# Top-k scores kept in SBUF instead of a DRAM scratch, and the first tile's expert selection split by halves of the heads

## The chip, the cores and the metric

One core of a Trainium2 chip. The metric is the device time of one execution in microseconds; the kernel before has a median of 4454.07 us in three runs (4450.77 to 4454.44).

## The reference, cut to what matters

One decoder layer for 1024 prompt positions and 8 sample sequences of 4 new positions each: differential attention and a gated MLP, mixed and added to x, then PEER, a layer of 16384 single-row experts. Only PEER and the score products ahead of it are touched:

```python
q = (xb @ w_q).reshape(blk, PEER_HEADS, 2, PEER_DHALF)           # 8 heads, 2 halves of 128
s = jnp.einsum('thpd,hpkd->thpk', q, subkeys)                    # 128 scores for each half
s1, i1 = lax.top_k(s[:, :, 0], PEER_TOPK)                        # 16 of each half
s2, i2 = lax.top_k(s[:, :, 1], PEER_TOPK)
cand = (s1[..., :, None] + s2[..., None, :]).reshape(blk, PEER_HEADS, 256)
top_s, sel = lax.top_k(cand, PEER_TOPK)                          # 16 of the 256 sums
idx = jnp.take_along_axis(cidx, sel, axis=-1)                    # 128 experts a token
g = jax.nn.softmax(top_s, axis=-1)
a = jnp.einsum('td,thkd->thk', xb, u_tab[idx])                   # gathered rows of 1024
wgt = g * jax.nn.gelu(a)
y = jnp.einsum('thk,thkd->td', wgt, v_tab[idx])
```

## The kernel before, in words

Tokens lie in nine tiles: 0 to 7 of 128 prompt tokens, tile 8 with the 32 sample tokens. A first phase makes the projections `z`. The second, `tail_phase`, is the one changed; each engine runs its own instruction stream in order, and streams meet only at semaphores. It has a front and a main loop.

The front (`FRONT`, L572) is a list of steps that every engine walks: attention of tiles 0 to 3 (`att`, 39 steps), then `mix` 0 (35 steps: output products, x2, h2, and in steps 24 to 32 the query products and scores of tiles 0 and 1). Between these 74 main steps `spread` places the 44 steps of `satt`, attention of the sample tokens over the paged cache, 64 MB of keys and 64 MB of values that POOL loads page by page into rings (`k_pair`, `v_page`). A query block of 256 columns and its scores are two steps of PE: `product` (L1203, matmul on L1223 for these blocks) and `half_scores` (L1227), in the order W12, W13, S0, W14, S1, ... W19, S6, S7. Before block j `product` waits for the semaphore of its weight slot, L1206, which counts, for query blocks, the load of the weights and of the block's sub-keys (L651). SP issues both in `w_load` (L859): three weight slots (`WR`), four sub-key buffers (`KR`); sub-keys of block c go out when the scores of block c - KR are done. ACT copies the queries (two buffers) and then the scores of both tiles out of PSUM into `scores_out`; SP stores them to the DRAM scratch `sc`.

Then comes the selection of tile 0 on DVE, 81 steps of `select` (L2013): SP reads the tile's scores back (`load_scores`, L954), DVE finds the top 16 of 16 halves, adds candidates, finds the top 16 of 8 heads, and turns places into expert numbers (`pick`, `experts`) and gates. With `s_idx` POOL starts the gathers.

The main loop goes over tiles t = 0 to 8 and over 128 slots a tile; four slots are a tick. In slot s DVE takes the dot product of all tokens with the s-th gathered row of u (`dot`, L2041); POOL issues one gather of u (`u_rows`, 128 rows of 4 KB, ring of 8) for tile t and one of v (`v_rows`, ring of 8, 20 at the end) for tile t - 1; PE adds four v rows a tick (`add_rows`, L1386). Beside the dots DVE does one step a slot of the selection of tile t + 1, from slot 36 on (`S0`), or, for tiles in `LATE`, two steps a slot from slot 84 on (`S1`). The remaining work is placed by a timetable written out by hand (`BACK`): mix 1 (tiles 2, 3) in ticks 0 to 41, attention of tiles 4 to 7 with mix 2 in 41 to 116, mix 3 in 116 to 168, mix 4 (tile 8) in 168 to 220. Each of these mixes has the same eight query blocks and scores.

## Time and profile before

| | us |
|---|---|
| median of the timed runs | 4454.07 |
| lowest, highest | 4450.77, 4454.44 |
| span of the profiled execution | 4438.0 |
| first phase and its end, about | 0 to 570 |
| front, about | 570 to 1131 |
| selection of tile 0 | 1141 to 1193 |
| gathers | 1194 to 4415 |

| engine | busy us | share of the span |
|---|---|---|
| PE | 2948.6 | 66% |
| DVE | 2540.2 | 57% |
| ACT | 583.0 | 13% |
| POOL | 2630.9 | 59% |
| DMA queue of POOL, 1272 MB | | 72.4% |
| DMA queue of SP, 287 MB | | 16.8% |

The profiled execution's time outside of its span is not recorded; its span is 16.1 us below the median. Shares of the whole span mix stages with different limits, so the stages are read one by one: busy time of an engine in a window, the share in which the 16 DMA engines were busy (it can come out a little above 1), and, in the timelines, the idle time ahead of an instruction with what released it. Some tiles share memory and show under another's name: `h_rows` is also the sample attention's output, `u_rows` and `v_rows` also hold cached keys and values, `scratch_h` and `scratch_x` are the DRAM copies of h2 and x2.

### The profile page before, as it was taken

To read this page: it belongs to the slowest core of one execution; us is meant where nothing else is said; L and a number is where in the kernel's file an instruction comes from. 1 tells how busy PE (TensorE), PEld (TensorE's weight loads), DVE (VectorE), ACT (ScalarE), POOL (GpSimd) and SP (SyncE) were. 2 spreads that over 40 slices of the span, in tenths; PEclk is the share of its full clock that TensorE was granted. 3 is DMA by queue.
4 is the path that set the end of the run, shared out by engine and by line. 5 is a ranking of instruction groups with operands and counts; after the bars stand their busy time and mean duration, and the time that the engine had idled before them with its cause. 6 is when DMAs were issued, how large, how long until landed. Compare 5 with 4: busy or idle time off the path is not lost.

```text
span 4438.0 us, 47427 instructions
## 1 busy us (share of the span) xinstructions
PE 2948.6 (66%) x16977; PEld 1816.4 (41%) x16977; DVE 2540.2 (57%) x5637; ACT 583.0 (13%) x1210; POOL 2630.9 (59%) x2513
## 2 busy tenths in 40 slices
PE   5999888689497768858776577756544345333355
PEld 3767556477376534425554355433211112000011
DVE  4568544211699479956744385565467457567411
ACT  2111233201020123421100011001000000000000
POOL 3232523322165677766666577666677677777675
PEclk8999988789698879878888798887766666566566
DMA  6543389997499999999999999999999999999999
GB/s 252 185 146 123 118 279 346 373 343 267 171 406 383 386 406 375 358 391 420 420 408 419 418 421 404 421 420 415 402 375 411 391 412 419 404 420 419 364 417 356
DMA packets 469940, 1582.51 MB, mean 357 GB/s; under 512 B 51782, under 2 KB 109607, under 8 KB 446604
## 3 DMA queue, kind: packets, MB, share of 16 engines
q0 software_dynamic: 351376, 1271.99, 72.4%
q1 hardware_dynamic: 115452, 286.53, 16.8%
q10 hardware_dynamic: 2880, 20.97, 1.3%
q8 instruction: 137, 2.24, 0.2%
q14 instruction: 95, 0.78, 0.0%
HBM read 1523.62 MB, written 55.80 MB: 356 GB/s over the span
## 4 chain that ended last, share of the span: by engine, by line
POOL 28%; DMA 20%; PE 19%; issue 11%; DVE 7%; POOLq 1%; ACT 1%; SPq 0%; DVEq 0%; ACTq 0%
DMA v_rows<-in_peer_v,expertsT 15%; POOL u_rows L1021 13%; POOL v_rows L1035 12%; PE ps_bank L1217 6%; PE ps_y L1386 5%; POOL v_rows_extra L1035 3%; DVE u_rows L2047 2%; DMA u_rows<-in_peer_u,experts 2%; PE ps_bank L1223 2%; DMA v_rows<-in_cache_v 2%; PE ps_bank L1138 1%; PE ps_y L1344 1%; PE ps_bank L1141 1%; DVE neg_max L1639 1%; PE ps_y L1303 1%
## 5 line engine op out<-in xcount | busy, mean ns | idle before, releaser
L2047 DVE CUSTOM_DVE_ANT_0 u_rows<-u_rows,h_rows 128x1024 f32<-128x1024 f32 x1056 | 1290.9, 1224 | 1135.3 <-DMA u_rows<-in_peer_u,experts 962.3
L1021 POOL DMA_INDIRECT u_rows<-in_peer_u,experts x1024 | 1103.8, 1078 | 463.0 <-issue 295.2
L1386 PE MATMUL ps_y<-v_rows,w_columns 128*32 128x512 f32 x3552 | 664.0, 884 | 949.7 <-DMA v_rows<-in_peer_v,expertsT 903.5
L1035 POOL DMA_INDIRECT v_rows<-in_peer_v,expertsT x888 | 954.6, 1075 | 514.6 <-PE ps_y L1386 270.3
L1386 PEld LDWEIGHTS ps_y<-v_rows,w_columns 128*32 128x32 f32 x3552 | 135.1, 140 | 1333.8 <-issue 1331.3
L1217 PE MATMUL ps_bank<-weights,turned_a 128*128 128x256 f32 (+1 forms) x2688 | 614.3, 389 | 19.9 <-DVE u_then_b L1740 10.5
L1217 PEld LDWEIGHTS ps_bank<-weights,turned_a 128*128 128x128 f32 (+1 forms) x2688 | 508.6, 191 | 159.4 <-issue 82.3
L1386 PE MATMUL ps_y<-v_rows_extra,w_columns 128*32 128x512 f32 x672 | 146.0, 1017 | 189.1 <-DMA v_rows_extra<-in_peer_v,expertsT 188.2
L287 PE MATMUL ps_z<-w_in_high,hT_high 128*128 128x512 f32 (+1 forms) x624 | 252.2, 404 | 27.1 <-ACTq L368 12.2
L1223 PE MATMUL ps_bank<-turned_a,weights 128*128 128x256 f32 (+1 forms) x1280 | 268.0, 369 | 0.9 <-ACT turned_a L1409 0.9
L1223 PEld LDWEIGHTS ps_bank<-turned_a,weights 128*128 128x128 f32 x1280 | 229.3, 198 | 62.9 <-issue 37.0
L237 POOL CAST w_in_high<-w_in_buf 128x4096 fp32r<-128x4096 f32 x14 | 50.7, 3619 | 336.0 <-PE ps_z L287 256.4
L287 PE MATMUL ps_z<-w_in_high,hT_low 128*128 128x512 f32 (+1 forms) x624 | 248.4, 398 | 0.0
L287 PE MATMUL ps_z<-w_in_low,hT_high 128*128 128x512 f32 (+1 forms) x624 | 247.8, 397 | 0.0
L1035 POOL DMA_INDIRECT v_rows_extra<-in_peer_v,expertsT x168 | 163.7, 975 | 51.2 <-issue 48.1
L1577 ACT ACTIVATE gelu_now<-a_now 128x16 f32<-128x16 f32 x66 | 14.2, 215 | 1317.0 <-DVE a_now L2047 1316.8
L1056 POOL DMA_DIRECT2D v_rows<-in_cache_v x128 | 67.6, 528 | 191.9 <-issue 190.6
L1138 PE MATMUL ps_bank<-kT,qT 64*128 64x512 f32 (+3 forms) x384 | 173.4, 559 | 11.5 <-DVE att_rows L1677 5.5
L1049 POOL DMA_DIRECT2D u_rows<-in_cache_kT x128 | 67.9, 530 | 152.9 <-issue 150.2
L1386 PEld LDWEIGHTS ps_y<-v_rows_extra,w_columns 128*32 128x32 f32 x672 | 28.5, 153 | 304.2 <-issue 304.2
L1441 ACT ACTIVATE prob<-ps_bank,exp_bias 128x512 f32<-128x512 f32 (+2 forms) x192 | 110.3, 578 | 268.7 <-DVE exp_bias L1645 193.3
L287 PEld LDWEIGHTS ps_z<-w_in_high,hT_high 128*128 128x128 f32 (+1 forms) x624 | 110.0, 176 | 77.8 <-ACTq L368 16.8
(262 smaller groups left out, 3753.5 us busy)
## 6 DMA issues: line engine op xcount, KB each, us to landing
u_rows<-in_cache_kT POOLq DMA_DIRECT2D x128, 512.0 KB, 6.1
v_rows<-in_cache_v POOLq DMA_DIRECT2D x128, 512.0 KB, 6.4
weights<-in_w_gates SPq DMA_DIRECT2D x48, 1024.0 KB, 8.2
weights<-in_peer_w_q SPq DMA_DIRECT2D x40, 1024.0 KB, 7.8
w_in_buf<-in_w_in POOLq DMA_DIRECT2D x14, 2048.0 KB, 9.8
weights<-in_w_att_out SPq DMA_DIRECT2D x20, 1024.0 KB, 8.1
weights<-in_w_gm_out SPq DMA_DIRECT2D x20, 1024.0 KB, 7.8
weights<-in_w_out SPq DMA_DIRECT2D x20, 1024.0 KB, 8.1
```

The costliest lines, as they stand in the source:

```text
L237: nc.gpsimd.tensor_copy(w[0][:, n % 2], w_raw[:]).then_inc(s_high, 1)
L287: last = nc.tensor.matmul(ps_z[0:r, n % RING, :], hT[lhs][:, k, t * P:t * P + r], w[rhs][:, b, k, :], start=k == 0 and (lhs, rhs) == (0, 0 ...
L1021: pool.indirect_dma_start(ur[:, slot, :], None, g.peer_u, bass.IndirectOffsetOnAxis(ap=col, axis=0)).then_inc(s_ur[slot], 16)
L1035: pool.indirect_dma_start((vx if other else vr)[:, slot, :], None, g.peer_v, bass.IndirectOffsetOnAxis(ap=idxT[:, t % 3, k:k + 1], axis=0) ...
L1049: pool.dma_start(skT[:, n % KP, e], g.cache_kT[bass.ds(page, 1)].rearrange("a p h c -> (a p) h c")).then_inc(s_sk[n % KP], 16)
L1056: pool.dma_start(svr[:, n % VP, :], g.cache_vp[bass.ds(page, 1)].rearrange("a p c -> (a p) c")).then_inc(s_svp[n % VP], 16)
L1138: last = nc.tensor.matmul(dst[:, 0:wd], qT[half, par, i * P:(i + 1) * P], kT[half, par, c * CB:c * CB + wd], start=True, stop=not edge)
L1217: last = nc.tensor.matmul(dst[0:r, i * QB:(i + 1) * QB], lT[:, k, i * P:i * P + r], wr[:, slot, k, :], start=k == 0, stop=k == KD - 1)
L1223: last = nc.tensor.matmul(dst[:, jj * QB:jj * QB + n], wr[:, slot, k, jj * P:(jj + 1) * P], A[:, k, 0:n], start=k == 0, stop=k == KD - 1)
L1386: last = nc.tensor.matmul(ps_y[32 * j:32 * (j + 1), b:b + CB], wcol[:, base:base + 32], (vx if four[j][0] else vr)[:, four[j][1], b:b + CB ...
L1441: takes(nc.scalar.activation(prob[:, m, c * CB:c * CB + wd], bank(("s", p, n, m, c))[:, 0:wd], ACT.Exp, bias=nbias[:, b, m:m + 1], scale=S ...
L2047: nc.vector.tensor_tensor_reduce(ur[:, slot, :], ur[:, slot, :], hrow[:, t % 2, :], 1.0, 0.0, ALU.mult, ALU.add, a[:, s:s + 1]).then_inc(s ...
```

## The change

Scores no longer go through DRAM. ACT copies each block's scores from PSUM into the selection's own buffer, one for even tiles (`scores`) and a new one for odd tiles (`scores_odd`). `scores_out`, half of `queryT` and two of the four sub-key buffers are gone. For mixes 1 to 4 ACT waits, before it writes the first scores, until the selection of the pair before has its expert numbers. DVE waits for the copy of a head's scores where it waited for the read.

In the front, sample attention is spread over the first 63 main steps and ends ahead of the query blocks of mix 0. Selection of tile 0 is `select_first(half, i)`, 50 steps for four heads each: steps 0 to 47 of the first half run in the front and give the first 64 experts; its gates are made in slots 8 and 9 of tile 0, and the second half runs one step a slot in slots 2 to 51. POOL's first 64 gathers wait for the first half, the next for the second. `turn_experts(0)` moves to tick 20. Tile 0 joins `LATE`. iota and gate2 are loaded at the start of the phase; h2 and x2 of the first tiles after step 25 of mix 0.

```diff
-    KR = 4
+    KR = 2
     TPT = P // TICK
-    FRONT = spread(every("att", 0) + every("mix", 0), every("satt", 0))
+    MIXED = att_steps(0) + 24
+    MAIN = every("att", 0) + every("mix", 0)
+    FRONT = spread(MAIN[0:MIXED], every("satt", 0)) + MAIN[MIXED:]
...
-    LATE = (3,)
+    LATE = (0, 3)
...
-            ("queryT", [P, 2, 2, QB]), ("scores_out", [P, 2, 2, QB]))
+            ("queryT", [P, 2, QB]), ("scores_odd", [P, HP * NKEYS]))
+        def scores_of(f):
+            return prob_sample[0][:, 0:HP * NKEYS] if f % 2 == 0 else sc_odd[:]
...
-                    if 26 <= k < 34:
-                        b = k - 26
-                        taken(sp, ("S", m, b))
-                        for i, t in enumerate(tl):
-                            r = rows(t)
-                            sp.dma_start(g.sc[t * P:t * P + r, b * QB:(b + 1) * QB], so[0:r, b % 2, i, :]).then_inc(s_sst[b % 2], 16)
...
-                load_scores(0)
+                    if (kind, k) == ("mix", 25):
+                        filled(sp, ("so", 4 * NSEQ - 1))
+                        for b in range(2):
+                            sp.wait_ge(s_sst2[b], 16 * H * NSEQ // 2)
+                        load_h2(0)
+                        load_h2(1)
+                        sp.dma_start(xy[:], g.x2[0:P, :]).then_inc(s_x, 16)
...
-                    if s == 0:
+                    if n == 0:
+                        pool.wait_ge(s_fh, FH_EXPERTS)
+                    elif s == (SLOTS // 2 if t == 0 else 0):
                         pool.wait_ge(s_idx if t < PT else s_pk, t + 1 if t < PT else 2 * QS)
...
-                turn_experts(0)
...
+                        if t == 0 and tick == 20:
+                            turn_experts(0)
...
-                        if b >= 2:
-                            filled(act, ("S", m, b - 2))
-                        copy(qTs[:, b % 2, :, 0:n], bank(("W", m, 12 + b)).rearrange("p (j n) -> p j n", j=2)[:, :, 0:n], ("W", m, 12 + b))
+                        if b >= 1:
+                            filled(act, ("S", m, b - 1))
+                        copy(qTs[:, :, 0:n], bank(("W", m, 12 + b)).rearrange("p (j n) -> p j n", j=2)[:, :, 0:n], ("W", m, 12 + b))
...
+                        if b == 0 and m == 0:
+                            filled(act, ("sb", NSEQ - 2))
+                        if b == 0 and m > 0:
+                            act.wait_ge(s_idf, tl[-1] - 1)
                         filled(act, ("S", m, b))
...
+                        for i, t in enumerate(tl):
+                            r = rows(t)
+                            last = nc.scalar.activation(scores_of(t)[0:r, b * QB:(b + 1) * QB], bank(("S", m, b))[0:r, i * QB:(i + 1) * QB],
+                                                        ACT.Copy)
+                        takes(last, ("S", m, b))
...
+                def select_first(half, i):
+                    lo, h0, n = half * HP // 2, half * PH // 2, PH // 2
+                    if i < 22:
+                        (halves_even, halves_odd)[i % 2](0, lo + i // 2, lo, lo + HP // 2)
+                    elif i == 22:
+                        floats(0, lo, lo + HP // 2)
+                        candidates(0, half)
+                    elif i < 37:
+                        (sums_even, sums_odd)[(i - 23) % 2](0, h0 + (i - 23) // 2, h0, h0 + n)
...
-                for i in range(STEPS):
-                    select(0, i)
-                turned_experts(0)
+                for i in range(48):
+                    select_first(0, i)
...
+                        if t == 0 and s in (8, 9):
+                            select_first(0, 40 + s)
+                        if t == 0 and 2 <= s < 52:
+                            select_first(1, s - 2)
+                        if t == 0 and s == 83:
+                            turned_experts(0)
```

## Rows read from the trace of the kernel before

**Rows 1.** Page section 4 (chain by engine); DMA view, issues of score copies, sub-keys.

```profile
POOL 28%; DMA 20%; PE 19%; issue 11%; DVE 7%; POOLq 1%; ACT 1%; SPq 0%; DVEq 0%; ACTq 0%
...
scratch_scores<-scores_out SPq DMA_DIRECT2D x64, 128.0 KB, 6.8
...
scores<-scratch_scores SPq DMA_DIRECT2D x8, 1024.0 KB, 12.9
...
subkeys<-in_peer_subkeysT SPq DMA_DIRECT2D x40, 128.0 KB, 8.7
```

**Rows 2.** Windows of 100 us: each engine's busy time, granted clock, DMA share, GB/s.

```profile
1100.00:1200.00 100.00, 36.99 (x251) 32.31 (x250) 53.79 (x221) 10.64 (x16) 9.03 (x13) 0.67 0.34 125
...
2400.00:2500.00 100.00, 83.84 (x448) 60.87 (x448) 39.66 (x66) 9.79 (x19) 66.13 (x64) 0.93 1.03 418
```

**Rows 3.** Timeline of PE: start, us, line, tile, count, [idle before <-releaser].

```profile
1058.74 8.43 PE L1223 MATMUL ps_bank<-turned_a,weights 128*128 128x256 f32 x32
...
1121.67 7.07 PE L1223 MATMUL ps_bank<-turned_a,weights 128*128 128x256 f32 x32
...
1128.58 2.01 PE L1233 MATMUL ps_bank<-subkeys,queryT 128*128 128x128 f32 x16
```

**Rows 4.** Timelines of DVE and POOL around tile 0's selection, same columns.

```profile
1141.35 0.49 DVE L1892 MAX8 half_top<-scores 128x8 f32<-128x128 f32 x2 [34.82 <-DMA gate<-scratch_mod]
...
1162.64 0.75 DVE L1927 MAX8 best<-scores 128x8 f32<-128x256 f32 x2
...
1177.44 0.17 DVE L1948 COPY best_first<-best 128x8 f32<-128x8 f32 x1
...
1189.91 2.34 DVE L1986 TENSOR_REDUCE best_key<-scores_rest 128x64 f32<-128x1024 f32 x2
...
1193.75 1.03 POOL L1021 DMA_INDIRECT u_rows<-in_peer_u,experts  x1 [82.93 <-DVE experts L1999]
```

**Rows 5.** Windows of the front's two stages; value pages loaded after 1058.7.

```profile
655.00:890.00 235.00, 181.13 (x2354) 124.53 (x2350) 81.27 (x241) 64.79 (x144) 90.49 (x174) 0.83 0.94 353
...
890.00:1058.00 168.00, 147.63 (x1558) 121.84 (x1554) 30.87 (x73) 21.00 (x36) 44.94 (x86) 0.90 0.86 323
...
L1056 POOL DMA_DIRECT2D v_rows<-in_cache_v x10: 527/527/551, 1062.1 to 1090.0; - x10
```

**Rows 6.** Tile 0's stretch: its window and its end on DVE.

```profile
1198.00:1469.00 271.00, 220.54 (x1025) 193.39 (x1024) 238.34 (x558) 40.95 (x65) 162.62 (x132) 0.91 0.98 385
...
1469.23 0.29 DVE L2039 CAST expertsT<-ps_turned 128x128 uint32<-128x128 f32 x1 [3.67 <-PE ps_turned L1363]
```

**Rows 7.** Timelines of SP and PE: loads and start of mix 1.

```profile
1137.63 0.44 SPq L888 DMA_DIRECT2D turned_b<-scratch_h  x1
...
1197.46 42.91 PE L1217 MATMUL ps_bank<-weights,turned_a 128*128 128x256 f32 x189 [0.88 <-ACT turned_a L1409]
```

**Rows 8.** Timeline of SP: loads of one query block and one sub-key pair.

```profile
1476.13 0.33 SPq L865 DMA_DIRECT2D weights<-in_peer_w_q  x1
...
1477.02 0.33 SPq L869 DMA_DIRECT2D subkeys<-in_peer_subkeysT  x1
```

**Rows 9.** By line: L952 in the gathers, L936 with idle DMA; landing times.

```profile
L952 SPq DMA_DIRECT2D h_rows<-scratch_h x4: 303/421/422, 3833.6 to 3834.9; - x4
...
DMA to landing us min/median/max: 5.4/6.7/7.7
...
L936 SPq DMA_DIRECT2D scratch_scores<-scores_out x6: 320/432/707, 1122.5 to 1131.9; - x6
...
DMA to landing us min/median/max: 1.9/2.0/2.3
```

**Rows 10.** PE's lines in score stages of mix 1, 3, 4.

```profile
L1386 PE MATMUL ps_y<-v_rows,w_columns 128*32 128x512 f32 x108 | 17.7, 782 | 16.7 <-DMA v_rows<-in_peer_v,expertsT 16.7
...
L1386 PE MATMUL ps_y<-v_rows,w_columns 128*32 128x512 f32 x100 | 16.0, 760 | 19.1 <-DVE y_gated L2065 9.8 <-DMA v_rows<-in_peer_v,expertsT 9.1
...
L1386 PE MATMUL ps_y<-v_rows,w_columns 128*32 128x512 f32 x168 | 38.6, 1056 | 44.8 <-DMA v_rows<-in_peer_v,expertsT 44.8
```

More of the change, by code:

```diff
@@ L684, in tail_phase @@
         prob_sample = [sb(n, [P, HP * NKEYS + NDEC]) for n in ("scores", "scores_rest")]
-        sc, rest = [n[:, 0:HP * NKEYS].rearrange("p (n c) -> p n c", c=NKEYS) for n in prob_sample]
-        q = prob_sample[0][:, 0:HP * NKEYS]
+        rest = prob_sample[1][:, 0:HP * NKEYS].rearrange("p (n c) -> p n c", c=NKEYS)
         top = sb("half_top", [P, HP, TOPK])
@@ L759, in tail_phase @@
         s_w8 = [g.sem(f"m_weights{n}") for n in range(WR)]
-        s_sst = [g.sem(f"m_scores_stored{n}") for n in range(2)]
         s_sqa, s_hss, s_hsd, s_hrs, s_an, s_a, s_m, s_x2, s_ms, s_sx, s_rx, s_hn, s_h2 = [g.sem("m_" + n) for n in (
@@ L823, in qk_load @@
                         sp.wait_ge(s_xst, 16 * 2 * tiles_of(p)[0])
-                        for b in range(2):
-                            sp.wait_ge(s_sst[b], 16 * 4 * tiles_of(p)[0])
+                        filled(sp, ("S", tiles_of(p)[0] // 2 - 1, PH - 1))
                     if h >= 2:
@@ L882, in mix @@
                         if m > 0:
-                            for b in range(2):
-                                sp.wait_ge(s_sst[b], 16 * 4 * 2 * m)
+                            filled(sp, ("S", m - 1, PH - 1))
                         for i, t in enumerate(tl):
@@ L1029, in v_rows @@
                     if n == VLAST + RV:
-                        for b in range(2):
-                            pool.wait_ge(s_sst[b], 16 * 4 * TILES)
+                        filled(pool, ("S", len(PAIRS_MIX) - 1, PH - 1))
                         pool.wait_ge(s_xst, 16 * 2 * TILES)
@@ L1572, in gate_exp, with first_gate_exp @@
                     nc.scalar.activation(best[0:r], best[0:r], ACT.Exp).then_inc(s_ex, 1)
+                def first_gate_exp(half):
+                    hs = slice(half * PH // 2, (half + 1) * PH // 2)
+                    act.wait_ge(*((s_fh, FH_DIFFERENCE), (s_df, 1))[half])
+                    nc.scalar.activation(best[:, hs], best[:, hs], ACT.Exp).then_inc((s_exh, s_ex)[half], 1)
                 def gelu(t, c):
```

157 lines of the change are left out of this document (92 added, 65 removed).

## The prediction

> **What bounds the kernel now.** The page's chain by engine comes first: no engine leads, POOL and DMA together have about half, and POOL's part is the issue of gathers [rows 1]. The windows then show two regimes. From about 1200 us to the end the DMA engines are full: 418 GB/s at a share of 1.03 in a typical stretch, with PE at 84% and DVE at 40% [rows 2]. Ahead of it lies a hole: in 1100 to 1200 us the DMA share is 0.34 [rows 2]. The timelines say what the hole is. PE starts the first of mix 0's eight query blocks at 1058.74 and ends the last scores at 1130.6 [rows 3]; DVE then sits 34.82 us idle and starts the selection of tile 0 at 1141.35, and POOL, idle for 82.93 us, issues the first gather at 1193.75 [rows 4]. (The 34.82 us are put down to the gate load, which is queued just behind the read of the scores on SP and landed last.) So the change is worth what three stretches say: the hole, tile 0 behind it, and the full stretch with its bytes.
>
> The profiled execution has a span of 4438.0 us; the median of the timed runs is 4454.07 us, 16.1 us more for start and end. I make the sum on the span and carry the difference over to the median.
>
> **1. The front: -53 us.** Three things shift the first gather. First, sample attention's steps go into the first 63 main steps where they had 74, so more of the cache must come by query block 0. Only 10 of 128 value pages come after 1058.7, 5.2 MB [rows 5]; at 418 GB/s [rows 2] that is 13 us. But in the attention steps (655 to 890 us) the DMA share is 0.94 already and PE is idle for 54 of 235 us [rows 5]. At their end, 39 main steps, satt stands at step 39 x 44/63 = 27 where it stood at 23; a step loads four key and four value pages of 512 KB, so 17 MB more must have come: 40 us, of which the unused 6% of 235 us cover 14. About 26 us late there. The mix steps behind them give some back: four key steps of 1.9 us are off PE, 8 us, and about half of PE's idle 20 us in 890 to 1058 [rows 5], when the cache is asked for less. So query block 0 starts at 1058.7 + 9 = 1068 (bounds 0 and +25).
>
> Second, from there to the selection's end. Five query blocks (8.43, then 7.07 us each) and four score steps at 1.0 [rows 3] make 41 us to the fourth head's scores. Here the change hides a new wait: `w_load` puts a block's sub-keys on the same semaphore that `product` waits on, and with KR = 2 the sub-keys of block c are issued only after the scores of c-2, which stand directly ahead of query block c on PE. With four buffers there were two blocks between. So blocks 2, 3 and 4 each wait for a load that has just been issued: 0.5 us of issue and 2.0 us landing while DMA is idle [rows 9], 8 us for three. ACT's copies, 0.8. Then DVE: by then all but two key halves are done (4 us), the candidates 1.4, four of eight heads' sums 8 (eight took 1162.64 to 1177.44), places 1.2, six of twelve picks at 1.17 (two took 2.34) 7, indices and POOL's start 1.4 [rows 4]. In sum 41 + 8 + 0.8 + 23 = 73 us, where it was 1193.75 - 1058.74 = 135. The first gather is issued at 1068 + 73 = 1141: 53 us earlier (bounds 30 and 65). The score stores, the read and the loads of iota and gate2 that stood in the hole are gone from it.
>
> **2. Tile 0: +22 us.** The second half's selection is not saved, it moves between tile 0's row products. From 1141.35 to POOL's start at 1193.75 a selection takes 52 us [rows 4]; half of it and the first half's gates are 27 us more on DVE, which already has 238 of 271 us there [rows 6]. Cover is the idle 33 us. I let 5 of the 27 go into waits for the first rows and the rest lengthen the tile. Bounds: +10, if most of the idle time takes it; +45, if none does and mix 1 comes late as well. For that speak two things. LATE now has tile 0, so selection 1 runs two steps a slot in slots 84 to 124, and tile 1's first gather waits for slot 123 while gathers of tile 0 run dry. And mix 1's loads, which SP issued at 1137.6 in the hole, 60 us ahead of their use at 1197.46 [rows 7], now follow the last scores of mix 0 (about 1068 + 83) and meet gathers, so PE starts mix 1 some 20 us later relative to the first gather than before.
>
> **3. Bytes: -30 us.** 64 stores of 128 KB and 8 reads of 1 MB [rows 1] are 8.4 MB each way. Tiles 2 to 7's fall into the full stretch: 12.6 MB at 418 GB/s [rows 2], 30 us. Bounds -12 (reads alone, and not all of them bind) and -34 (with the sample tile and tile 1's read).
>
> **4. The score stages of mix 1 to 4: +39 us.** The same wait on sub-keys stands here with gathers running: six blocks of eight in each mix. Today a sub-key load follows its block's weights by 0.9 us [rows 8] and lands in 8.7 us [rows 1]; alone it should be quicker. Nearest in size and state are four 128 KB loads among the gathers, 5.4 to 7.7 us; the other end is 2.0 with DMA idle [rows 9]. I take 6.0 + 0.5 for issue: 6 x 6.5 = 39 us on PE in a mix. What hides it: PE's own waits for gathered rows, 16.7 us in mix 1 and 44.8 in mix 4 [rows 10], and the ring of eight value rows, whose landing goes on for about 10 us when PE stops. That leaves 13 us for each of mixes 1 to 3 and nothing for mix 4. In line behind the waiting PE are the `add_rows` of gathered values; POOL then waits for their slots, and the gathers of u behind them in its order. Bounds 0 (landing 2.0: 6 x 2.5 = 15 is hidden) and +90 (7.7 and no ring: 6 x 7.7 - 16 = 30 for three mixes).
>
> One query buffer in place of two costs about 1 us a mix behind the last block; ACT's copies into two tiles are two instructions of about 0.4 us for one of 0.60; its wait for the previous pair's indices ends ticks earlier in the timetable. SP waits from mix step 20 for the first scores and stores x2 and h2 after that; nobody needs them before the next tile. I set these at 0 to +5, taken as 0.
>
> Of the wait's price the Trainium skill says otherwise: "DMA: Bandwidth & Descriptors", section "Anatomy of one DMA", gives a transfer (of GpSimd's queue) about 2.0 us fixed plus its bytes at 436 GB/s, 2.3 us for these 128 KB (an estimate by that page). By it the fourth term would be 0 and the sum 39 us lower. The idle-queue landing of 2.0 us agrees; the 5.4 to 7.7 us among gathers [rows 9] do not, and I go by them.
>
> **Sum.** -53 + 22 - 30 + 39 = -22: span 4416, median 4432 us.
>
> **The rivals.** *Waits covered (0.20).* The sub-key waits vanish in PE's waits for rows and DVE takes the second half into idle time: 4454 - 53 + 12 - 30 = 4383. For it: PE is not the bound in the full stretch [rows 2].
> *The sub-key wait decides (0.18), slower.* Six waits a mix at 7.7 us, with no help from the ring, are 30 us over PE's idle time in three mixes and 2 us in the fourth: +92 for +39, so 4432 + 53 = 4485. It turns the sum to a loss from a landing at which the term reaches 61 us, 20 a mix: about 6 us without the ring, 7.7 with it. "Double-buffer for performance" in the Trainium skill, "Trainium Kernel Development and Optimization", section "Best Practices", is a rule beside it: there are still two buffers, but no work between the release and the next need.
> *Tile 0 gives it all back (0.17).* DVE with 265 of 271 us of work, late loads and a starved start of tile 1 cost +45 for +22: 4455, no change.
> *Forecast as summed (0.45),* 4410 to 4452.
>
> **How the numbers follow.** A measurement of this kernel can tell 0.2%, 9 us, from no change: 4445 to 4463. Faster: 0.40 of the forecast, 0.20 and 0.02 of the third rival, 0.62. Same: 0.05 and 0.11, 0.16. Slower: 0.18 and 0.04, 0.22. The range 4380 to 4480 leaves out the lower part of the first rival and more than half of the second.
>
> **What would show it.** The first gather's issue near 1141 us; tile 0's expertsT of tile 1 about 293 us behind the first product; no scratch_scores queue; query blocks of PE (the L1223 line) preceded by idle time named after subkeys, 2 to 3 us in the front, 5 to 8 in mix 1 to 3; DMA share below 0.97 in those stages. If those waits are under 3 us or the share stays at 1.02, my fourth term is wrong and the time goes to the first rival; a first gather behind 1170 would make the first term wrong.

## The result, and the profile after

The changed kernel has a median of 4480.43 us in four runs (4472.94 to 4483.52) beside 4454.25 for the kernel before: ratio 1.0053, 95% interval [1.0038, 1.0068], so it is slower by half a per cent. On another chip the ratio was 1.0096 [1.0073, 1.0119] (e9 below). Its profiled execution has a span of 4480.8 us and a time of 4482.64. Start and end are thus some 2 us here, as in every later run; the 16 us that the prediction took for them were mostly the profiled execution of before lying that far below its median. The timed runs of one kernel lie 5 to 38 us apart, so below I go by stages for causes and by ratios for worth. A stage of one profiled execution has scatter too: e6, e13 and e17 are one kernel, and their tiles 1 to 6 took 2364.0, 2363.9 and 2378.0 us.

The chain by engine and the groups that carry the new wait (busy us, mean ns, idle time before and its releaser):

```profile
POOL 27%; PE 22%; DMA 20%; issue 11%; DVE 6%; POOLq 1%; ACT 0%; SPq 0%; DVEq 0%; ACTq 0%
...
L1217 PE MATMUL ps_bank<-turned_a,weights 128*128 128x256 f32 (+1 forms) x1280 | 301.0, 400 | 60.8 <-DMA subkeys<-in_peer_subkeysT 59.0
```

PE has gained three points of the chain, DVE lost one [rows 1]; the queues of the score copies are gone, and 59 us of PE's idle time are new, named after the sub-keys. The front on PE's, DVE's and POOL's timelines (start, us, line, tile, idle before):

```profile
1100.22 3.68 PE L1177 MATMUL ps_bank<-ident,mixed 128*128 128x128 f32 x16 [11.10 <-DVE mixed L1802]
1104.78 14.05 PE L1217 MATMUL ps_bank<-turned_a,weights 128*128 128x256 f32 x64 [0.88 <-ACT turned_a L1404]
1121.86 7.17 PE L1217 MATMUL ps_bank<-turned_a,weights 128*128 128x256 f32 x32 [2.14 <-DMA subkeys<-in_peer_subkeysT]
1132.41 7.17 PE L1217 MATMUL ps_bank<-turned_a,weights 128*128 128x256 f32 x32 [2.49 <-DMA subkeys<-in_peer_subkeysT]
...
1173.31 7.17 PE L1217 MATMUL ps_bank<-turned_a,weights 128*128 128x256 f32 x32 [2.09 <-DMA subkeys<-in_peer_subkeysT]
...
1197.92 3.64 PE L1177 MATMUL ps_bank<-ident,turned_b 128*128 128x128 f32 x16 [14.64 <-DMA mixed<-scratch_att]
1202.45 57.62 PE L1211 MATMUL ps_bank<-weights,turned_a 128*128 128x256 f32 x256 [0.89 <-ACT turned_a L1404]
...
1121.10 0.49 DVE L1900 MAX8 half_top<-scores 128x8 f32<-128x128 f32 x2 [20.93 <-ACT scores_odd L1538]
...
1174.99 1.03 POOL L1016 DMA_INDIRECT u_rows<-in_peer_u,experts  x1 [88.19 <-DVE experts L2078]
...
1486.01 0.28 DVE L2096 CAST expertsT<-ps_turned 128x128 uint32<-128x128 f32 x1
```

Query block 0 starts 46 us later than before [rows 3], the first gather is only 19 us earlier [rows 4], and tile 0 ends 17 us later [rows 6]. Below, the score stage of a mix is the stretch with its query blocks and scores. The windows (us, each engine's busy time, granted clock, DMA share, GB/s) of the two parts of the front, of tile 0, and of the stretches with the score stages of mix 1 and 2, after and then before:

```profile
655.00:900.00 245.00, 193.51 (x2513) 133.90 (x2512) 81.37 (x254) 67.03 (x159) 97.32 (x186) 0.87 0.95 353
900.00:1105.00 205.00, 163.47 (x1703) 133.95 (x1703) 42.42 (x97) 26.71 (x44) 52.48 (x101) 0.86 0.75 279
...
1175.00:1486.00 311.00, 232.17 (x1089) 203.32 (x1088) 265.17 (x675) 49.91 (x80) 146.85 (x131) 0.87 0.89 340
...
1440.00:1640.00 200.00, 114.45 (x534) 77.48 (x534) 105.78 (x207) 24.81 (x58) 109.46 (x101) 0.75 0.83 317
2400.00:2600.00 200.00, 117.91 (x579) 76.45 (x578) 78.12 (x131) 17.74 (x42) 123.68 (x114) 0.78 0.96 381
```

```profile
1440.00:1640.00 200.00, 131.94 (x651) 83.08 (x651) 117.49 (x265) 37.13 (x81) 139.21 (x124) 0.80 1.01 396
2400.00:2600.00 200.00, 130.13 (x680) 86.05 (x684) 93.80 (x242) 14.16 (x28) 131.05 (x128) 0.83 1.03 419
```

The attention part takes the DMA engines as full as before but lasts longer [rows 5]; the mix part behind it leaves a quarter of them idle; tile 0 is 311 us with DVE busy for 265 of them [rows 6]; and the DMA share of the stretch of mix 2 fell from 1.03 to 0.96, that of mix 1 from 1.01 to 0.83.

### The profile page after: what moved, and what is told of

Its sections match the earlier page's. It is cut to its first block, busy times and chain, and to the rows that moved or that the text cites. A ratio compares the mean times of both kernels' runs of the same rounds, so it can differ in the third digit from the quotient of the medians.

```text
span 4480.8 us, 47361 instructions
## 1 busy us (share of the span) xinstructions
PE 2996.1 (67%) x16977; PEld 1854.1 (41%) x16977; DVE 2534.5 (57%) x5648; ACT 584.5 (13%) x1244; POOL 2626.1 (59%) x2513
## 4 chain that ended last, share of the span: by engine, by line
POOL 27%; PE 22%; DMA 20%; issue 11%; DVE 6%; POOLq 1%; ACT 0%; SPq 0%; DVEq 0%; ACTq 0%
DMA v_rows<-in_peer_v,expertsT 14%; POOL u_rows L1016 12%; POOL v_rows L1029 11%; PE ps_bank L1211 7%; PE ps_y L1380 6%; PE ps_bank L1217 4%; POOL v_rows_extra L1029 3%; DVE u_rows L2104 2%; DMA v_rows<-in_cache_v 2%; DMA subkeys<-in_peer_subkeysT 1%; DMA u_rows<-in_peer_u,experts 1%; DMA v_rows_extra<-in_peer_v,expertsT 1%; PE ps_bank L1132 1%; PE ps_y L1338 1%; PE ps_bank L1135 0%
## 5 line engine op out<-in xcount | busy, mean ns | idle before, releaser
L1217 PE MATMUL ps_bank<-turned_a,weights 128*128 128x256 f32 (+1 forms) x1280 | 301.0, 400 | 60.8 <-DMA subkeys<-in_peer_subkeysT 59.0
L1217 PEld LDWEIGHTS ps_bank<-turned_a,weights 128*128 128x128 f32 x1280 | 255.2, 222 | 129.5 <-DMA subkeys<-in_peer_subkeysT 75.3
L1132 PE MATMUL ps_bank<-kT,qT 64*128 64x512 f32 (+3 forms) x384 | 174.4, 562 | 11.1 <-DVE att_rows L1685 6.4
L287 PEld LDWEIGHTS ps_z<-w_in_high,hT_high 128*128 128x128 f32 (+1 forms) x624 | 110.6, 177 | 77.7 <-ACTq L368 16.8
```

The lines of the kernel that those rows point to most:

```text
L287: last = nc.tensor.matmul(ps_z[0:r, n % RING, :], hT[lhs][:, k, t * P:t * P + r], w[rhs][:, b, k, :], start=k == 0 and (lhs, rhs) == (0, 0 ...
L1132: last = nc.tensor.matmul(dst[:, 0:wd], qT[half, par, i * P:(i + 1) * P], kT[half, par, c * CB:c * CB + wd], start=True, stop=not edge)
L1217: last = nc.tensor.matmul(dst[:, jj * QB:jj * QB + n], wr[:, slot, k, jj * P:(jj + 1) * P], A[:, k, 0:n], start=k == 0, stop=k == KD - 1)
```

## The experiments

The table has all kernels by their stages, in us. "Tile 0" runs from POOL's first gather to DVE's cast of expertsT at the end of that tile, "tiles 1 to 6" from there to the cast that ends tile 6. Stages are of one profiled execution each, ratios of all timed runs, each to the kernel before on the same chip. e1 to e5 ran on one chip, e6 to e9 on another, and so did e10 to e13, e14 to e17, and e18 and e19. "Spread" and "packed" say how sample attention's steps lie among the front's main steps; "+ bytes" are stores added to the kernel that no later step reads.

| kernel | ratio to before [95%] | query block 0 | first gather | tile 0 | tiles 1 to 6 |
|---|---|---|---|---|---|
| before (first profile) | | 1058.7 | 1193.8 | 275.5 | 2368.0 |
| after (first profile) | 1.0053 [1.0038, 1.0068] | 1104.8 | 1175.0 | 311.0 | 2399.8 |
| e1 old spread | 1.0043 [1.0028, 1.0059] | 1068.8 | 1152.5 | 307.0 | 2403.5 |
| e2 sub-key semaphores | 1.0034 [1.0019, 1.0050] | 1106.5 | 1176.0 | 311.2 | 2367.4 |
| e4 whole selection first | 1.0112 [1.0089, 1.0135] | 1116.5 | 1236.0 | 278.0 | 2384.9 |
| e5 even selection | 1.0070 [1.0058, 1.0082] | 1100.9 | 1170.7 | 296.8 | 2402.6 |
| e6 = e1 + e2 + e5 | 0.9916 [0.9894, 0.9938] | 1077.0 | 1157.2 | 294.8 | 2364.0 |
| e7 no DRAM copy, alone | 0.9935 [0.9912, 0.9958] | 1075.0 | 1191.5 | 278.5 | 2362.2 |
| e8 = e6, spread over 28 | 0.9896 [0.9873, 0.9919] | 1088.4 | 1156.5 | 294.1 | 2364.4 |
| e9 after again | 1.0096 [1.0073, 1.0119] | 1113.5 | 1184.1 | 312.9 | 2411.8 |
| e10 = e6 + bytes | 0.9997 [0.9980, 1.0014] | 1077.0 | 1154.7 | 294.5 | 2405.5 |
| e11 before, packed | 1.0084 [1.0054, 1.0114] | 1097.0 | 1224.3 | 280.4 | 2369.7 |
| e12 before again | 1.0009 [0.9989, 1.0028] | 1061.0 | 1195.0 | 276.2 | 2367.7 |
| e13 = e6 | 0.9911 [0.9885, 0.9938] | 1082.7 | 1160.2 | 291.0 | 2363.9 |
| e14 = e6, four sub-key buffers | 0.9881 [0.9860, 0.9901] | 1074.8 | 1150.2 | 292.9 | 2354.4 |
| e15 = e14 + bytes | 0.9944 [0.9925, 0.9963] | 1066.2 | 1141.6 | 294.2 | 2384.9 |
| e16 = e7, four sub-key buffers | 0.9933 [0.9909, 0.9956] | 1072.2 | 1184.1 | 278.3 | 2355.4 |
| e17 = e6 | 0.9913 [0.9895, 0.9931] | 1083.4 | 1160.6 | 291.1 | 2378.0 |
| e18 before, one query buffer | 1.0004 [0.9992, 1.0016] | 1065.1 | 1200.1 | 277.0 | 2369.2 |
| e19 before + bytes | 1.0081 [1.0060, 1.0102] | 1065.2 | 1199.7 | 279.7 | 2405.4 |

### The front: e1, e11, e8

```diff
-    FRONT = spread(MAIN[0:MIXED], every("satt", 0)) + MAIN[MIXED:]
+    FRONT = spread(MAIN, every("satt", 0))
...
 # SP: wait for ("so", 31), load_h2(0), load_h2(1), x2: from mix step 25 to behind the front
```

> The changed kernel with sample attention's steps spread over all main steps of the front again, as in the kernel before; SP's wait for sample attention and the first loads of h2 and x2 go behind mix 0 for that. Theory 1 (the front): packing sample attention into 63 of the main steps makes the attention steps wait for cache pages, and is all of the 46 us by which query block 0 starts late (1104.8 for 1058.7). Then block 0 is back at 1059 to 1065, the first gather at 1130 to 1155 (DVE now ends sample attention's sums only around 1125, ahead of the selection), and the median falls by 25 to 45 us against the changed kernel, to 4435 to 4455. Rival: the delay comes from what follows the attention steps (the uncovered hand-over of h2 and the sub-key waits in a mix 0 without other work); then block 0 stays behind 1090 and the median within 10 us of 4480.

Query block 0 came back to 1068.8, 4 us behind the expected range, and the first gather to 1152.5, just inside "1130 to 1155". What holds the gather now is named by DVE, which takes sample attention's last sum and only then starts the selection:

```profile
1124.06 0.42 DVE L1886 TENSOR_TENSOR h_rows<-h_rows,ps_y 128x256 f32<-128x256 f32 x1 [20.85 <-PE ps_y L1344]
1124.40 0.48 DVE L1899 MAX8 half_top<-scores 128x8 f32<-128x128 f32 x2
```

The median, 4460.37, stayed above the expected 4455, and the changed kernel was not measured on that chip; its ratio was 1.0053 on one chip and 1.0096 on another, so what this edit alone is worth in time is loose. e11 makes the comparison from the other side, on one chip:

```diff
-    FRONT = spread(every("att", 0) + every("mix", 0), every("satt", 0))
+    FRONT = spread(MAIN[0:MIXED], every("satt", 0)) + MAIN[MIXED:]      # in the kernel before
```

> The kernel before with one edit of the change alone: sample attention's steps packed into the first 63 main steps. Theory: in the attention steps the DMA engines carry 340 to 350 GB/s at a share of 0.91 to 0.95, so four more steps of 4.2 MB take 45 to 55 us there, and the mix steps give back 5 to 20; query block 0 comes 25 to 45 us later than in the kernel before on the same chip, the first gather as much, and the median is 25 to 45 us longer (ratio 1.006 to 1.010). Rival (the prediction's step): the mix steps give back most of it, query block 0 comes 9 us later, ratio 1.002.

Beside e12, the kernel before on the same chip, query block 0 comes 36 us later, the first gather 29, and the ratios differ by 0.75%: packing is the larger part of the lost front. The windows of the attention part and the mix part show where, e12 first, then e11:

```profile
575.00:853.00 278.00, 231.43 (x2505) 152.75 (x2505) 110.62 (x359) 89.43 (x220) 98.18 (x187) 0.85 0.93 338
853.00:1061.00 208.00, 175.67 (x1944) 141.87 (x1944) 44.14 (x105) 30.73 (x51) 60.58 (x116) 0.87 0.89 338
```

```profile
575.00:890.00 315.00, 256.81 (x2955) 172.34 (x2956) 114.75 (x370) 94.38 (x227) 119.59 (x228) 0.84 0.95 349
890.00:1097.00 207.00, 162.86 (x1702) 132.90 (x1701) 42.44 (x97) 26.75 (x44) 52.47 (x101) 0.86 0.78 290
```

In the attention part 32 more cache pages came (112 key and 78 value pages for 96 and 62), 16.8 MB, and it lasted 37 us more; the share only went from 0.93 to 0.95. In the mix part PE lost 12.8 us of work, and the part got 1 us shorter. PE's waits in it, e12 first, then e11 (what waited for what: us in total, times, longest):

```profile
PE ps_y L1344 <- DMA v_rows<-in_cache_v: 23.2, 9, 10.6
PE ps_y L1344 <- DVE h_rows L1879: 4.4, 1, 4.4
PE ps_turned L1344 <- DMA v_rows<-in_cache_v: 3.7, 2, 2.1
```

```profile
PE ps_turned L1346 <- DMA v_rows<-in_cache_v: 21.4, 6, 9.3
PE ps_bank L1185 <- DVE mixed L1796: 11.1, 1, 11.1
PE ps_y L1346 <- DMA v_rows<-in_cache_v: 10.8, 4, 5.0
```

Value pages are waited for no less than before (32.2 us for 26.9), and the hand-over of h2 from DVE, 11.1 us, stands bare: in e12 no such wait is among PE's longest, since steps of sample attention lay in its time. e8 packs less:

```diff
-    MIXED = att_steps(0) + 24
+    MIXED = att_steps(0) + 28
...
 # SP's loads at mix step 29; the rest as e6
```

> As the run with three edits, but sample attention's steps are packed into the attention steps and 28 mix steps (the changed kernel: 24, the other run: all 35), so that they end about one score step ahead of the fourth head's scores. If DVE's last sum of sample attention is what holds the first gather in the run with all steps (1124 there, with the fourth head's scores at 1110), the first gather comes 5 to 15 us earlier than there, at 1133 to 1147, and the median is 3 to 12 us lower. Rival: the cache pages that must come earlier delay query block 0 by more than that; then the first gather is no earlier and the median equal or up to 10 us higher.

Query block 0 came 11 us later than in e6 and the first gather at the same time: selection 0 no longer waits for the last sum, but starts from later scores. By the ratios it is a draw, 0.9896 and 0.9916 with overlapping intervals.

### The sub-keys: e2, e14

```diff
-            n[slot] += 16 if j < 12 else 32
+            n[slot] += 16
...
-                        sp.dma_start(kr[:, c % KR], g.subkeysT[c]).then_inc(s_w8[slot], 16)
+                        sp.dma_start(kr[:, c % KR], g.subkeysT[c]).then_inc(s_kr[c % KR], 16)
...
 def half_scores(m, b):
                     taken(pe, ("W", m, 12 + b))
+                    pe.wait_ge(s_kr[b % KR], 16 * (PH // KR * m + b // KR + 1))
```

> The changed kernel, still with two sub-key buffers, but the sub-key loads have semaphores of their own, and PE waits for them ahead of a head's scores and no longer ahead of its query block. Theory 2 (the sub-keys): the wait of a just issued load ahead of six query blocks costs 2.1 to 2.5 us each in the front and more than its own idle time in mix 1 to 3, where PE stands still while rows of the ring are not used up. Then the first gather comes 8 to 12 us earlier (1163 to 1167), the score stages of mix 1 and 2 shorten by 10 us or more each, and the median falls by 25 to 45 us. Rival: the score stages are long for other reasons (late rows behind a late tile 0, a slower granted clock); then only the front's 8 to 12 us come back and the median falls by 5 to 15 us.

Tiles 1 to 6 are back at the length of before, 32 us shorter: 14.6 us of it in tile 1 and 15.3 in tile 3, the tiles with the score stages of mix 1 and 2. Mix 3 has these waits too, but tiles 4 to 6, in which it lies, got only 5 us shorter. PE's waits in its score stage, the changed kernel first, then e2, show why:

```profile
PE ps_bank L1217 <- DMA subkeys<-in_peer_subkeysT: 14.7, 5, 4.4
PE ps_y L1380 <- DMA v_rows<-in_peer_v,expertsT: 6.2, 3, 3.2
```

```profile
PE ps_y L1382 <- DMA v_rows<-in_peer_v,expertsT: 15.9, 5, 9.6
```

There two thirds of the sub-key waits took the place of waits for gathered rows. In the front e2 gave nothing: scores followed each other at 7.8 us for 10.2, but a wait of 3.45 us for weights came in its place, and the first gather stayed behind the expected 1163 to 1167. What the wait had cost is in PE's query blocks of mix 1; e9's timeline, then the groups and the window of the stage (e9; e12; e14):

```profile
1511.29 8.86 PE L1217 MATMUL ps_bank<-turned_a,weights 128*128 128x256 f32 x32 [1.96 <-DMA subkeys<-in_peer_subkeysT]
1531.44 7.96 PE L1217 MATMUL ps_bank<-turned_a,weights 128*128 128x256 f32 x32
1546.07 8.86 PE L1217 MATMUL ps_bank<-turned_a,weights 128*128 128x256 f32 x32 [3.92 <-DMA subkeys<-in_peer_subkeysT]
1561.35 10.05 PE L1217 MATMUL ps_bank<-turned_a,weights 128*128 128x256 f32 x32 [5.53 <-DMA subkeys<-in_peer_subkeysT]
...
L1217 PE MATMUL ps_bank<-turned_a,weights 128*128 128x256 f32 x256 | 68.2, 433 | 16.0 <-DMA subkeys<-in_peer_subkeysT 15.1 <-ACT turned_a L1404 0.9
L1380 PE MATMUL ps_y<-v_rows,w_columns 128*32 128x512 f32 x96 | 13.3, 675 | 9.3 <-DMA v_rows<-in_peer_v,expertsT 9.3
1487.00:1600.00 113.00, 88.08 (x416) 66.94 (x417) 43.16 (x77) 10.69 (x28) 63.45 (x58) 0.87 0.88 341
```

```profile
L1223 PE MATMUL ps_bank<-turned_a,weights 128*128 128x256 f32 x256 | 57.8, 385 | 0.9 <-ACT turned_a L1409 0.9
L1386 PE MATMUL ps_y<-v_rows,w_columns 128*32 128x512 f32 x96 | 15.0, 749 | 9.0 <-DMA v_rows<-in_peer_v,expertsT 9.0
1464.00:1552.00 88.00, 78.98 (x416) 59.79 (x417) 34.56 (x61) 10.80 (x20) 59.23 (x54) 0.94 1.02 411
```

```profile
L1216 PE MATMUL ps_bank<-turned_a,weights 128*128 128x256 f32 x256 | 59.3, 391 | 0.9 <-ACT turned_a L1403 0.9
1436.00:1527.00 91.00, 79.83 (x418) 60.74 (x417) 39.07 (x70) 10.57 (x28) 61.15 (x58) 0.92 0.96 383
```

The stage is 25 us longer in e9 than in e12: 15.1 of waits, and 10.4 more of busy time, at a granted clock of 0.87 for 0.94. Eight of the 10.4 are in the four blocks behind waits of 2 to 5.5 us, which take 8.8 to 10 us for 7.1. And PE's wait for gathered rows, which should have hidden the sub-keys', is the same 9.3 for 9.0. A wait alone does not make the next block slow: in e9's front six blocks stand behind waits of 2.1 to 2.9 us and take 7.17 us each. Windows of a block there and of two slow ones (the waits in front of them were 2.10, 3.92 and 5.53 us):

```profile
1130.50:1137.50 7.00, 6.94 (x32) 6.14 (x33) 0.07 (x1) 0.00 (x0) 0.00 (x0) 1.00 1.03 375
1546.00:1555.00 9.00, 8.93 (x35) 7.57 (x36) 3.70 (x6) 0.00 (x0) 6.85 (x6) 0.81 1.02 417
1561.30:1571.30 10.00, 9.95 (x33) 8.29 (x34) 2.47 (x4) 0.00 (x0) 0.00 (x0) 0.70 0.51 209
```

With semaphores of their own and two buffers, SP still stands at each head's scores ahead of a sub-key load, and the weights behind it go out late. e14 removes that too:

```diff
-    KR = 2
+    KR = 4
...
+        qsel = sb("q_by_rows", [P, 2, H, 32])
+        topf, key = [qsel[:, n].rearrange("p h c -> p (h c)").rearrange("p (n k) -> p n k", k=k) for n, k in ((0, TOPK), (1, SLOTS))]
...
 # sub-keys on the weights' semaphores, as before; topf and key had tiles of their own
```

> The kernel with three edits, but with four sub-key buffers and their loads on the weights' semaphores, as before (room for them: two small tiles of the selection lie in a buffer of sample attention that is free by then). Theory: with semaphores of their own two buffers still hold SP at each head's scores, so that weights are issued late (PE waits of 2 to 4 us for weights in the score stages, tiles 1 of 410 us for 400); with four buffers the score stages are as long as before the change and the median is 10 to 30 us below the control's, ratio 0.984 to 0.989. Rival: these waits hide behind others; within 8 us of the control, ratio 0.990 to 0.993.

Tiles 1 to 6 lost another 10 us against e13, and this is the fastest kernel of all: 0.9881 [0.9860, 0.9901], some 53 us below the kernel before. By the medians it is 15 us below e17, the two-buffer kernel on the same chip (4394.98 and 4410.05; the ratios' intervals overlap by a little). Between e7 and e16, which differ in the same way, tiles 1 to 6 lost 7 us and the ratio stayed (0.9935 and 0.9933). So the two buffers cost some 10 us, less surely than the shared semaphore.

### Tile 0: e4, e5

```diff
-    LATE = (0, 3)
+    LATE = (3,)
...
+                for i in range(STEPS):
+                    select(0, i)
...
 # this stands ahead of the main loop, and POOL's first gather waits for all of it; select_first is gone
```

> The changed kernel with the whole selection of tile 0 ahead of the first gather, and the selection of tile 1 one step a slot from slot 36, as before; the copies from PSUM and the two sub-key buffers stay. Theory 3 (tile 0 gives the half back): the second half costs tile 0 at least what the front gains by it. Then the first gather is 22 to 28 us later, at 1197 to 1203, tile 0 is 28 to 40 us shorter (275 to 285), and the median is 4465 to 4482. Rival: the halves earn what they save in the front, and tile 0 is long because mix 1's loads come late; then tile 0 stays above 295 and the median rises by 12 to 25 us, to 4492 to 4505.

Tile 0 is 33 us shorter, but from query block 0 to the first gather it takes 119 us for 70. Ahead of the gather the halves save more than half a selection, since four query blocks with their scores, at 10 us each, also go behind it; the expectation had left these out. The rival was nearer by the time, the theory by tile 0.

```diff
-    LATE = (0, 3)
+    LATE = (3,)
...
+                        if t == 0 and s >= 52:
+                            for i in range((s - 52) * STEPS // 74, min((s - 51) * STEPS // 74, STEPS)):
+                                select(1, i)
-                        if t < PT and t not in LATE and S0 <= s < S0 + STEPS:
+                        if 0 < t < PT and t not in LATE and S0 <= s < S0 + STEPS:
```

> The changed kernel, but in tile 0 the selection of tile 1 goes evenly through slots 52 to 125 (one step a slot, a few with two) where the changed kernel runs two steps a slot from slot 84. Theory 3a: the two steps a slot starve the gathers at the end of tile 0 (slots 88 to 127 took 108 us for 89), so an even spread shortens tile 0 by 8 to 18 us and the median by as much, to 4462 to 4472. Rival: DVE's sum of work and the late mix 1 set tile 0's length, wherever the steps stand; then tile 0 stays within 4 us of 311 and the median within 6 us of 4480.

```profile
1171.00:1467.00 296.00, 232.90 (x1081) 203.47 (x1080) 264.24 (x676) 49.13 (x78) 150.56 (x132) 0.88 0.92 357
```

```profile
1236.00:1514.00 278.00, 221.47 (x1040) 195.29 (x1039) 238.16 (x559) 43.89 (x70) 171.58 (x136) 0.90 0.96 367
```

(e5, then e4.) DVE has the same 264 us of work as in the changed kernel (265), and tile 0 is 14 us shorter: these came from two steps a slot at its end. The other 19 us between e5 and e4 go with the second half in tile 0, its own work on DVE and whatever else changes with the earlier gather; no run parts them. The ratio of e5 alone, 1.0070, lies between the two of the changed kernel, so its worth in time is not shown by it. Halves still pay: e16 to e14 and e7 to e6 differ by them alone (with the even spread), by 0.9933 to 0.9881, clear of the intervals, and by 0.9935 to 0.9916, inside them.

### Together, and the copy alone: e6, e7, e9

e6 has the three edits of e1, e2 and e5 together; e7 has those of e1, e2 and e4; e9 is the changed kernel on the same chip.

> The three edits together: sample attention's steps spread over all main steps of the front, sub-key loads on semaphores of their own, and the selection of tile 1 evenly through slots 52 to 125 of tile 0. In the profiled runs they took 20, 32 and 14 us off the changed kernel's end one by one. Theory: the three are separate causes and add up, so the end falls by 55 to 66 us against the changed kernel and the ratio to the kernel before is 0.990 to 0.994. Rival: they hide each other (a front that ends earlier only waits longer for the first tile's rows, and what the sub-keys cost comes back as waits for rows); then no more than 35 us come back and the ratio is 0.998 to 1.002. The first gather stays at 1145 to 1155 either way, since DVE takes sample attention's last sum ahead of the selection.

> The part of the change that takes away the DRAM copy, alone: scores copied from PSUM to the buffers, with the old spread of the front, the whole selection of tile 0 ahead of the first gather, and sub-key loads on semaphores of their own. The first gather comes 41 us behind the last scores where it came 63 us behind them before: at 1175 to 1190 for 1193.8. The score stages are as before. Theory: the saved bytes are worth 10 us or less by the tiles in which nothing else differs (1 to 4 us a tile in the changed kernel), so the sum is -10 to -25 us, ratio 0.994 to 0.998. Rival (term 3 as predicted): the bytes are worth 30 us behind tile 0; then -40 to -50 us, ratio 0.989 to 0.991.

> The changed kernel as it is, beside the other runs of this call: the ratio to the kernel before should again be 1.004 to 1.007, the profile's milestones within 8 us of those of the first profile. It gives the other runs a changed kernel from the same chip to be set against. If its ratio is 1.009 or more, the single edits of the first call were each worth some 15 to 20 us more than their ratios said.

e9 has a median of 4495.71 and e6 of 4415.13: 81 us, so the three causes add up, and to more than the profiles of the single edits (66). e13 and e17, the same kernel as e6, gave 0.9911 and 0.9913. e7 gave 0.65%, 30 us by the medians. The gap from query block 0 to the first gather is 18 us shorter in it (116 us for 134), but query block 0 itself comes later, so its first gather is only 2 to 9 us ahead of those of before, e12 and e18. Its tiles 1 to 6 are 6 us shorter than e12's. The rest of the 30 is not placed: e7's profiled execution lies 15 us above its median, e12's 11 below.

### The bytes: e10, e15, e16, e18, e19

```diff
+                    if 26 <= k < 34:
+                        filled(sp, ("S", m, k - 26))
+                        for t in tl:
+                            if t < PT:
+                                sp.dma_start(g.sc[t * P:(t + 1) * P, (k - 26) * QB:(k - 25) * QB], g2[:, 0:QB]).then_inc(s_sb, 16)
...
+                        if tick == (20 if t in LATE else 8):
+                            for n in range(2):
+                                sp.dma_start(g.sc[NT + t * P:NT + (t + 1) * P, n * D:(n + 1) * D], g2[:]).then_inc(s_sb, 16)
```

> The kernel with three edits, with the bytes of the DRAM copy put back as stores that nobody waits for: a 128 KB store per tile and head at mix steps 26 to 33 (from gate2, into a scratch of DRAM) and two of 512 KB per tile at tick 8, for tiles 0 to 7; 8.4 MB and 8.4 MB, as the copy moved, though the second half is written where the copy read. Term 3 as predicted (12.6 MB in the full stretch at 418 GB/s): the time rises by about 30 us against the control of this call (0.67%). Rival (the full stretch isn't bound by bytes alone, as the tiles behind the first gather suggest, which took 0 to 6 us less in sum without the copy): it rises by less than 10 us.

Nobody waits for the stores, but SP stands at each head's scores ahead of them, as it did in the kernel before. Against e13, on the same chip, the median rose by 37 us and tiles 1 to 6 by 41.6, against the rival.

> As the run with four sub-key buffers, with the copy's bytes put back as stores that nobody waits for (as in the earlier run). There they cost 37 us by the medians, in the tiles with score stages (7 to 12 us each), though the kernel without the copy, beside the kernel before, has its tiles 1 to 7 only 5 us shorter. Theory: the bytes are dear only while loads are just in time (two buffers); with four buffers they cost 5 to 15 us. Rival: the bytes cost what 418 GB/s says whatever the buffers do; then 30 to 40 us over the run with four buffers.

> The DRAM copy's removal alone, with four sub-key buffers: old spread of the front, whole selection of tile 0 ahead of the first gather. With two buffers and their own semaphores this was 0.9935 of the kernel before, of which the gap from the last scores to the first gather gave 18 to 22 us. Theory (bytes worth 30 us, but two buffers took 20 of them back): ratio 0.986 to 0.990. Rival (the bytes are worth 5 to 10 us in this kernel): ratio 0.992 to 0.995.

The casts that end tile 0 and tile 6, e14, then e15:

```profile
1443.10 0.29 DVE L2095 CAST expertsT<-ps_turned 128x128 uint32<-128x128 f32 x1 [0.55 <-PE ps_turned L1356]
3797.52 0.29 DVE L2095 CAST expertsT<-ps_turned 128x128 uint32<-128x128 f32 x1 [3.85 <-PE ps_turned L1356]
```

```profile
1435.77 0.29 DVE L2105 CAST expertsT<-ps_turned 128x128 uint32<-128x128 f32 x1 [0.54 <-PE ps_turned L1366]
3820.71 0.29 DVE L2105 CAST expertsT<-ps_turned 128x128 uint32<-128x128 f32 x1 [4.11 <-PE ps_turned L1366]
```

2354.4 and 2384.9: 30.5 us for 12.6 MB between these marks (6.3 in the score stages, 6.3 at tick 8), which is about the 418 GB/s of the prediction. So my theory that bytes are dear only beside just-in-time loads fell. Yet e16, which takes the same bytes off, has tiles 1 to 6 just 12 us shorter than e12. The DMA engines stayed as good as full there and moved 402 GB/s for 406 (tiles 1 to 6 of e12, then e16):

```profile
1471.00:3839.00 2368.00, 1512.22 (x7662) 871.66 (x7660) 1487.93 (x3446) 295.12 (x651) 1676.91 (x1537) 0.79 1.02 406
```

```profile
1462.00:3818.00 2356.00, 1522.79 (x7663) 874.02 (x7661) 1488.15 (x3446) 294.06 (x675) 1677.98 (x1537) 0.78 1.01 402
```

Two more runs looked for the rest: e18 has one query buffer in the kernel before, e19 has stores like those of e10 on top of the copy.

> The kernel before with one query buffer in place of two, and nothing else of the change. Theory: the single buffer costs what the prediction said, about 1 us a mix; ratio 0.999 to 1.002, tiles 1 to 6 within 5 us of 2368 us in sum. Rival: the single buffer lengthens the score stages and took back 15 to 25 us of what the saved bytes gave; tiles 1 to 6 are 2383 to 2393 us, ratio 1.003 to 1.006.

> The kernel before with its copy of the scores in DRAM and, on top, stores of the same sizes and places that nobody waits for (128 KB per tile and head in mix 1 to 3, 512 KB twice per tile at tick 8): 14.7 MB more. At 418 GB/s that is 35 us. If the bytes of the full stretch cost what that rate says, the ratio is 1.006 to 1.010 and tiles 1 to 6 are 25 to 40 us longer in sum; if the kernel before hides bytes of this kind (as its removal, 6 to 12 us in these tiles, suggests), the ratio is below 1.004.

The single query buffer costs nothing. Bytes put onto the kernel before cost 37.7 us in tiles 1 to 6 (beside e12). So by the profiles putting on costs 30 to 42 us there, and taking off gave 6 to 12. By the medians the two sides are closer: e7 and e16 each gained 30 us, their first gathers came 2 to 9 and 10 to 16 us earlier than those of before, e12 and e18, and that leaves 21 to 28 and 14 to 20. What taking the bytes off is worth thus lies between 6 and 28 us and isn't settled. If the low end holds, something else in the kernels with direct copies costs some 20 us in these tiles, or stores into a fresh scratch are dearer than the copy was; no run tests either.

e12 is the kernel before once more, for a profile from the chip of e10, e11 and e13:

> The kernel before as it is, beside the others on their chip, for a profile of the same chip. Ratio 1.000 within 0.003; query block 0 at 1055 to 1080, since the kernels with the same spread of the front had it at 1069 to 1077 on other chips and the first profile at 1059.

e13 and e17 are the kernel of e6 again, beside e10 and beside e14 to e16:

> The kernel with three edits as it is (old spread, sub-keys with semaphores of their own, tile 1's selection evenly through tile 0), as the control of the run with the bytes put back. Ratio again 0.989 to 0.994.

> The kernel with three edits and two sub-key buffers again, as the control of this call: ratio 0.989 to 0.994.

## Why the prediction was wrong, by its own steps

Forecast -22 us, measured +42.8 between the two profiled executions (4438.0 and 4480.8) and +26 between the medians. In the profiles: front -19 for -53, tile 0 +35 for +22, all behind it +26 for +9. The sums of the prediction come out as it gives them, though its second rival counts the landing without the 0.5 us of issue that term 4 adds.

**Term 1, the front: this step failed.** "Query block 0 starts at 1058.7 + 9" was 46 late for 9. Packing alone is 36 (e11), by two errors. The attention part came 37 us late for 26. The 17 MB were right, but were priced at the rate of the full stretch, 418 GB/s; at the attention part's own rate, 338 to 349 at a share of 0.93 to 0.95, they are 48 to 50 us for 40. The cover of 14 was near: 11 to 13 by the same working. The larger error is the mix part, which gave 1 us back where I had 18: the work that left it had been filling the wait for h2, now bare. Some 10 us more are there with the old spread as well (1066 to 1083 for 1059 to 1065): in e13's attention part 2506 matmuls took 248.7 us at a granted clock of 0.80, in e12's (above) 2505 took 231.4 at 0.85.

```profile
575.00:865.00 290.00, 248.68 (x2506) 165.82 (x2507) 107.31 (x352) 88.95 (x219) 96.53 (x184) 0.80 0.87 316
```

What lowered the clock there isn't settled. The other step, 73 us from query block 0 to the first gather, was right, and so were its parts: 70.2, with 23.0 on DVE behind the fourth head's scores, and waits of 2.1 to 2.5 us against "0.5 + 2.0".

**Term 2, tile 0: right in kind, +35 for +22,** inside the bounds of 10 to 45. Of the two reasons named for the upper end, two selection steps a slot cost 14 (e5). The other happened, but its cost is not shown: mix 1's loads were issued late, and PE idles 14.64 us for `mixed` ahead of it and starts its products 27 us behind the first gather, for 4 before [rows 4, 7].

**Term 3, bytes: not settled.** In tiles 1 to 6 of the profiles it is -6 to -12 for -30 (e7, e16 against e12), by the medians -14 to -28. The rate itself held when bytes were put on in e15 (30.5 us for 12.6 MB); in e19 and e10 they cost more.

**Term 4, sub-keys: the sum near, the working wrong.** 32 us from the shared semaphore (e2), some 10 more from two buffers under SP's order (e13, e14): 42 for 39, and the 10 is within the scatter of one profile. The landing was near, a median of 5.7 us for 6.0 (the changed kernel's sub-key loads behind 1260 us):

```profile
DMA to landing us min/median/max: 2.0/5.7/15.1
```

But PE's wait is 0.2 to 5.5 us and not 6.5: part of the landing goes by while PE adds rows that stand between. In mix 1 nothing of it is hidden, where I had 27 us of cover; in mix 3 two thirds are. And slow blocks behind the waits, which I had no term for, add about half as much again in mix 1 (8 us on 15.1). The estimate that I set beside it from the Trainium skill, "DMA: Bandwidth & Descriptors", section "Anatomy of one DMA", 2.3 us, agrees with the waits in the front (2.1 to 2.5, from SP's queue) and not with the 5.7 among the gathers. My conclusion from it, term 4 at zero, was wrong: mix 1's 15.1 us of waits were not hidden, though they are below the cover that I had counted on. The rule of the Trainium skill, "Trainium Kernel Development and Optimization", section "Best Practices" (double-buffer for performance), agrees with e14 as the prediction read it: four buffers gave 10 us against e13's two by the profiles and 15 against e17's by the medians, while e16 against e7 shows 7 by the profiles and none by the ratios.

**Rivals.** "The sub-key wait decides" (4485) comes near by its time, not by its cause: its wait was worth some 42 us and not 92; the sign was turned by the front. "Tile 0 gives it all back" had +35 of its +45. "Waits covered" held for two thirds of mix 3's waits and for neither tile 0 nor mix 1. The sign that was to refute term 1, a first gather behind 1170, did: 1175.

## What to carry to other kernels

Price moved bytes at the rate of the stretch they move into, and before moving a filler step, ask which wait it was filling. A buffer count says nothing until you find where its release stands in the queue: when the release is the instruction right ahead of the next need, the load is on the path however many buffers there are, and a semaphore shared with something needed earlier moves the need forward. When a change bundles four edits, measure them apart: the removal of the copy and the halves are worth 1.2% here (e14), and what came with them, the packing, the two buffers with their shared semaphore, and the two steps a slot, cost more than that.

## What the runs showed of the hardware that was not expected

In the score stage of mix 1 the 32 matmuls behind a PE wait of 2 to 5.5 us took 8.8 to 10 us for 7.1, so part of them ran at the lower of the clock's two levels (1.2 GHz for 2.4; granted clock 0.70 to 0.81 in two of these blocks), and the slower matmuls cost 10.4 us beside 15.1 of waits. In the front, waits of 2.1 to 2.9 us left the next 32 at 7.17 us and a granted clock of 1.00. What else it takes was not tested. And with the DMA engines at a share near 1.0, 12.6 MB more of stores lengthened tiles 1 to 6 by 30.5, 37.7 and 41.6 us in three kernels (e15, e19, e10), 2.4 to 3.3 us for each MB.
